# Differential attention heads: the two maps joined on VectorE, one diagonal to turn them, and a third map of 128 rows

## The edit

VectorE joins the two maps ahead of the turn: it multiplies map 1 by sign and by the ratio of the row sums and adds map 0, in place (`merged`). `turn` then takes one product with one diagonal per block of 128 keys, where it took two. The third map is treated over all 128 rows on every engine, where it was 8 rows. For the last head the order on ScalarE and VectorE is changed: the second exponential stands ahead of the split of the last turned group, and the third map's `biased` stands behind `merged`.

```diff
-        D = at("D", [P, 2, P], F32)
+        D = at("D", [P, P], F32)
...
                 for x, kb in enumerate(GROUPS[g]):
-                    for m in range(2):
-                        pe.matmul(DT[:, c0:c0 + P], maps[:, e % 2, m, kc], D[:, m, :], start=x == 0 and m == 0, stop=m == 1,
-                                  skip_group_check=True)
-                    last = pe.matmul(DT[:, c0 + P:c0 + MQ], maps[0:2 * TAIL, e % 2, 2, kc], D_tail[0:2 * TAIL, :],
-                                     start=False, stop=True, skip_group_check=True)
+                    pe.matmul(DT[:, c0:c0 + P], maps[:, e % 2, 0, kc], D[:], start=x == 0, stop=True, skip_group_check=True)
+                    last = pe.matmul(DT[:, c0 + P:c0 + MQ], maps[:, e % 2, 2, kc], D_tail[:], start=False, stop=True,
+                                     skip_group_check=True)
...
             exps(3, 0)
             late_split(0)
+            exps(3, 1)
             turned_hi(2, 2)
-            exps(3, 1)
             late_split(1)
             exps(3, 2)
...
+            def merged(e):
+
+                dve.wait_ge(de_done, 3 * e + 2)
+                dve.reciprocal(rl[:, 0:2], ls[:, 0:2]).then_inc(coef_ready, 1)
+                dve.wait_ge(coef_ready, 4 * e + 1)
+                dve.scalar_tensor_tensor(coef[:, 1:2], rl[:, 1:2], signs[:, 1:2], ls[:, 0:1], ALU.mult, ALU.mult).then_inc(coef_ready, 1)
+                dve.wait_ge(coef_ready, 4 * e + 2)
+                dve.scalar_tensor_tensor(maps[:, e % 2, 0, :], maps[:, e % 2, 1, :], coef[:, 1:2], maps[:, e % 2, 0, :],
+                                         ALU.mult, ALU.add)
+
             def diagonals(e):
...
-                for m in range(2):
-                    dve.tensor_scalar(D[:, m, :], ident, coef[:, m:m + 1], None, ALU.mult)
-                dve.tensor_scalar(D_tail[tail, :], tail_rows[tail, :], coef[tail, 2:3], None, ALU.mult).then_inc(d_ready, 1)
+                dve.tensor_scalar(D[:], ident, rl[:, 0:1], None, ALU.mult)
+                dve.tensor_scalar(D_tail[:], tail_rows, coef[:, 2:3], None, ALU.mult).then_inc(d_ready, 1)
...
                 biased(e, 2)
+                if e == 0:
+                    merged(0)
                 evacuate(FILL_DIFF[e][1])
                 if e:
                     turned_lo(e - 1, 1)
+                    merged(e)
                 evacuate(FILL_DIFF[e][2])
                 diagonals(e)
...
-            for g in range(3):
+            for g in range(2):
                 turned_lo(2, g)
-                if g == 2:
-                    late_lo(0)
                 biased(3, g)
+            late_lo(0)
+            turned_lo(2, 2)
+            merged(3)
+            biased(3, 2)
             head_out(2)
             diagonals(3)
```

More of the change, by code:

```diff
@@ L1678, in exps @@
             def exps(e, r):
-                rows = slice(0, P if r < 2 else 2 * TAIL)
                 act.wait_ge(nm_ready, 3 * e + r + 1)
-                act.activation(maps[rows, e % 2, r, :], maps[rows, e % 2, r, :], ACT.Exp, scale=SLOPES[e], bias=nm[rows, r:r + 1],
-                               accum_out=ls[rows, r:r + 1]).then_inc(de_done, 1)
+                act.activation(maps[:, e % 2, r, :], maps[:, e % 2, r, :], ACT.Exp, scale=SLOPES[e], bias=nm[:, r:r + 1],
+                               accum_out=ls[:, r:r + 1]).then_inc(de_done, 1)
             def turned_hi(e, g):
@@ L2290, in biased @@
                     dve.wait_ge(dt_full, 3 * (e - 1))
-                dve.tensor_tensor_reduce(maps[rows, e % 2, r, :], DS[r].rearrange("p a b -> p (a b)")[rows, :],
-                                         dist[rows, r // 2, :], 1.0, -3.0e38, ALU.add, ALU.max,
-                                         mx[rows, r:r + 1]).then_inc(ds_read, 1)
+                dve.tensor_tensor_reduce(maps[:, e % 2, r, :], DS[r].rearrange("p a b -> p (a b)"),
+                                         dist[:, r // 2, :], 1.0, -3.0e38, ALU.add, ALU.max,
+                                         mx[:, r:r + 1]).then_inc(ds_read, 1)
@@ L2294, in biased @@
                 dve.wait_ge(ds_read, 3 * e + r + 1)
-                dve.tensor_scalar(nm[rows, r:r + 1], mx[rows, r:r + 1], -SLOPES[e], None, ALU.mult).then_inc(nm_ready, 1)
+                dve.tensor_scalar(nm[:, r:r + 1], mx[:, r:r + 1], -SLOPES[e], None, ALU.mult).then_inc(nm_ready, 1)
+            def merged(e):
[6 more added lines that the diff above has]
+                                         ALU.mult, ALU.add)
@@ L2297, in diagonals @@
             def diagonals(e):
-                tail = slice(0, 2 * TAIL)
                 dve.wait_ge(de_done, 3 * e + 3)
[L2301 to L2305, removed]
@@ L2306, in diagonals @@
-                dve.wait_ge(coef_ready, 2 * e + 2)
+                dve.reciprocal(rl[:, 2:3], ls[:, 2:3]).then_inc(coef_ready, 1)
+                dve.wait_ge(coef_ready, 4 * e + 3)
+                dve.tensor_tensor(coef[:, 2:3], rl[:, 2:3], signs[:, 2:3], ALU.mult).then_inc(coef_ready, 1)
+                dve.wait_ge(coef_ready, 4 * e + 4)
                 dve.wait_ge(dt_full, 3 * e)
-                for m in range(2):
-                    dve.tensor_scalar(D[:, m, :], ident, coef[:, m:m + 1], None, ALU.mult)
```

## The program it belongs to

```
w_in projections -> q1|q2, k1|k2, v           (per head, 64 + 64 wide)
s_i  = q_i k_i^T * scale - slope_e * |q_pos - k_pos|,  masked
w    = softmax(s_1) - lam * softmax(s_2)
out  = w @ v                                   then rms_norm over the head
```

## The kernel as it stood

| | |
|---|---|
| median of 3 runs | 1215.23 us (1213.96 to 1215.65) |
| the profiled execution's own time | 1213.56 us |
| its span, slowest of 8 cores | 1211.8 us (1201.7 to 1211.8) |
| PE, TensorE matmul | 1153.7 us busy, 95% of the span |
| DVE, VectorE | 769.9 us, 64% |
| ACT, ScalarE | 514.6 us, 42% |
| POOL, GpSimd | 338.7 us, 28% |
| chain that ended last | PE 84%; DVE 7%; issue 3%; ACT 2%; DMA 2%; POOL 1% |
| line L1158 (products with the diagonals), x128 | 270/275/377 ns min/median/max, first start 949.8, last 1040.8 us |
| line L1160 (products with the small diagonal), x64 | 247/258/268 ns |

### One profiled run, no edit

One profiled execution on the slowest core, in us unless ns is written; L12 is line 12 of the kernel. 1 busy time (PEld: TensorE's weight loads), 2 busy tenths in 40 slices (PEclk: granted clock), 3 DMA queues, 4 the chain that ended last, 5 costly groups with the idle time before them and its releaser, 6 DMA issues.

```text
span 1211.8 us, 16042 instructions; the slowest of 8 cores (1201.7 to 1211.8 us)
## 1 busy us (share of the span) xinstructions
PE 1153.7 (95%) x6188; PEld 993.7 (82%) x6188; DVE 769.9 (64%) x1092; ACT 514.6 (42%) x881; POOL 338.7 (28%) x240
## 2 busy tenths in 40 slices
PE   6989999999999999999999889899999999889997
PEld 5668888888888888888888667789999878889996
DVE  6766666666666666666665686766664345578875
ACT  7743333333333333333332454454643223477762
POOL 0222222222332222223331267322422221212201
PEclk9989999999999999999999989899999989999998
DMA  9311111111111111111111521212112105178870
GB/s 281 121 36 52 55 56 56 52 55 52 53 52 53 52 52 53 53 53 52 53 53 44 173 74 50 88 60 68 60 43 102 42 3 205 50 261 271 266 243 19
DMA packets 48396, 106.57 MB, mean 88 GB/s; under 512 B 5696, under 2 KB 18496, under 8 KB 48192
## 3 DMA queue, kind: packets, MB, share of 16 engines
q1 hardware_dynamic: 48320, 105.54, 27.3%
HBM read 103.39 MB, written 2.13 MB: 87 GB/s over the span
## 4 chain that ended last, share of the span: by engine, by line
PE 84%; DVE 7%; issue 3%; ACT 2%; DMA 2%; POOL 1%; SPq 0%; DVEq 0%; ACTq 0%; POOLq 0%
PE ps L873 18%; PE ps L875 18%; PE ps L874 18%; PE ps L1053 12%; PE ps L1180 6%; PE ps L1181 6%; PE ps L1081 2%; DMA raw<-w_v 1%; PE ps L1158 1%; DVE x L1915 1%; PE ps L1024 1%; DVE resid L1909 1%; PE ps L1203 1%; DVE wl L2328 1%; PE ps L1160 1%
## 5 line engine op out<-in xcount | busy, mean ns | idle before, releaser
L1844 DVE TENSOR_TENSOR op_lo<-op_sum,op_hi 128x512 fp32r<-128x512 f32 x118 | 90.8, 782 | 97.5 <-POOL op_sum L2489 96.2
L873 PE MATMUL ps<-operands_a,op_hi 128*128 128x512 f32 x352 | 138.1, 392 | 9.8 <-DVE b L1873 9.8
L2495 POOL TENSOR_TENSOR hidden<-hidden,rstd 128x512 f32<-128x512 f32 x44 | 69.8, 1589 | 259.6 <-ACT hidden L1444 259.6
L874 PE MATMUL ps<-operands_a,op_hi 128*128 128x512 f32 x352 | 137.5, 391 | 0.0
L875 PE MATMUL ps<-operands_a,op_lo 128*128 128x512 f32 x352 | 137.4, 390 | 0.0
L873 PE MATMUL ps<-hidden_r,wdh 128*128 128x512 f32 x320 | 125.6, 392 | 3.2 <-DVE wdl L1879 3.2
L874 PE MATMUL ps<-hidden_r,wdh 128*128 128x512 f32 x320 | 125.4, 392 | 0.0
L875 PE MATMUL ps<-hidden_r,wdl 128*128 128x512 f32 x320 | 125.4, 392 | 0.0
L1976 DVE TENSOR_TENSOR y<-ps,y 128x1024 f32<-128x1024 f32 x72 | 87.6, 1217 | 53.7 <-PE ps L875 53.7
L1407 ACT ACTIVATE hidden<-ps 128x512 f32<-128x512 f32 x80 | 47.9, 598 | 167.9 <-PE ps L875 166.5
L1180 PE MATMUL ps<-o,wh 128*128 128x264 f32 x416 | 104.4, 289 | 6.0 <-DVE o L2401 3.7
(11 more groups left out here) (280 smaller groups left out, 2752.7 us busy)
## 6 DMA issues: line engine op xcount, KB each, us to landing
raw<-wg SPq DMA_DIRECT2D x22, 512.0 KB, 4.7
raw<-wu SPq DMA_DIRECT2D x22, 512.0 KB, 4.6
raw<-wd SPq DMA_DIRECT2D x22, 512.0 KB, 4.5
wd_raw<-wd SPq DMA_DIRECT2D x80, 128.0 KB, 2.3
a_raw<-wg SPq DMA_DIRECT2D x22, 256.0 KB, 3.9
a_raw<-wu SPq DMA_DIRECT2D x22, 256.0 KB, 4.3
op_sum<-wg SPq DMA_DIRECT2D x20, 256.0 KB, 3.7
op_sum<-wu SPq DMA_DIRECT2D x20, 256.0 KB, 2.5
```

What stands on the lines that cost most here:

```text
L873: pe.matmul(out, wa, xa, start=start, stop=False, skip_group_check=True)
L874: pe.matmul(out, wa, xb, start=False, stop=False, skip_group_check=True)
L1844: dve.tensor_tensor(op_lo[:, op_slot(op), :, :], op_fp32(c, op), op_hi[:, op_slot(op), :, :].bitcast(F32), ALU.subtract).then_inc(op_ready, 1)
L2495: pool.tensor_tensor(g, g, rstd[:, tile(t)], ALU.mult).then_inc(scaled_silu, 1)
```

## Expected

The prediction took TensorE to bound the kernel between 925 and 1045 us; -9.8 us for large products, +1 for join and new order, -1 for a shorter wait gave about -9.8, so 1205.4 us, range 1201.5 to 1210.0.

## Timing with the edit

Run time went down by 0.85%.

The changed kernel takes 1206.01 us (median of 6 runs) where the kernel before takes 1215.44 us (median of 6). The ratio is 0.9915, 95% interval [0.9888, 0.9943]: 6.9 to 13.6 us less. The profiled execution took 1203.82 us; its span on the slowest core is 1202.0 us (1190.8 to 1202.0 over the cores).

The account below looks back on a forecast made before the run.

Parts of the forecast that it names:

- TensorE sets the end in this section, and what leaves its list comes straight off: Between 925 and 1045 us: TensorE, busy for all 18.00 us from 949 to 967 us, bounds; its savings shorten the path.
- The pair of large products holds 0.61 us of a block, 0.31 each, so 9.8 us go: In the turned groups: one large product less in each of 32 blocks, 0.31 us each, 9.8 us less.
- 128 rows in place of 8 get no price, since the column count stays: Small product of each turned block: its column count is kept, so 128 rows were given no price.
- The joins of heads 0 to 2 fall into idle time: VectorE, heads 0 to 2: joins of about 1.5 us each with small operations fall into idle time.
- The last head gives back 1 us for the join and the new order: Head 3: join ahead of the third map's scores, in a chain that begins earlier; 1 us charged, new order included.
- A shorter wait at the diagonal gives back 1 us: Near 970.57 us: one large diagonal less shortens TensorE's 1.78 us wait and the low-clock stretch; 1 us back in the mean.

## Looking back

### Why the prediction was right in its time and wrong in its parts

The kernel became faster because TensorE turns the maps in 13.5 us in place of 29.2, by two causes of about equal size. Leaving out one of two large products saves 7.1 us: with the join alone, the small product still on 8 rows, the groups took 22.07 us. The small product on 128 rows saves 8.6 us: with that alone, no join, they took 20.56 us, and that kernel ran at 0.9928 [0.9899, 0.9956] of the one before. In whole time the two don't add up: the kernel with the join alone ran at 0.9948 [0.9932, 0.9965] and the changed one at 0.9915 [0.9888, 0.9943], which can't be told from the 128 rows alone. On core 4 the section of the differential heads took 130.7 us before, 122.3 us with the rows alone, 123.1 us with the join alone and 120.0 us with both: part of the turning time came back as waits and lower clock. The forecast of 1205.4 us met the 1206.01 us measured by luck: of 15.7 us less turning it saw 9.8, and it missed some 4.6 us of waits and lower clock (the balance below).

- *TensorE sets the end in this section, and what leaves its list comes straight off.* Right for heads 0 to 2: TensorE is busy for 18.00 of 18 us in head 1's stretch after as before, and on core 4 the section fell from 130.7 to 120.0 us. Not for the last head: there TensorE waited 5.6 us before and 8.1 us after, and about half of what left its list came off (below).
- *The pair of large products holds 0.61 us of a block, 0.31 each, so 9.8 us go (32 times the unrounded half, 0.305).* The term was too large: a large product behind another holds 0.22 us (7.1 us over 32 blocks). The distance between starts in the old group also held the change from 8 rows back to 128; with 128 rows throughout and two large products, the pair took 0.53 us.
- *128 rows in place of 8 get no price, since the column count stays.* This step failed. It was the larger cause. With the small product on 8 or on 64 rows among products on 128, a block takes 0.73 us; with both on 128 or both on 64 rows it takes 0.45 us. So the two changes of the row count in a block cost 0.28 us together, 0.14 each in the mean, and the kernel before made two a block. The Trainium skill states in "TensorEngine Tiling (Array Packing)", section Key Properties, that changing the tiling mode drains TensorE. The runs agree in that the change costs and not the row count (0.73 against 0.45 us). That a product on 8 or 64 rows among products on 128 makes such a change of mode is an inference, and what drains no trace here shows.
- *The joins of heads 0 to 2 fall into idle time.* Right: without the joining pass the stretches of heads 0 and 1 at full clock, and of head 2 at 0.94, are the same within 0.1 us.
- *The last head gives back 1 us for the join and the new order.* Too little. The join pass alone costs 1.2 us there, by GpSimd's slower split: with the pass left out the last stretch took 39.7 us in place of 40.9. In the last stretch 6.3 us of turning went and the stretch fell by only 3.2 us (44.1 to 40.9). TensorE's idle time there grew by 2.5 us, and 1.1 us of that went when the pass was left out; a wait of 0.97 us for a split of head 2's first group is there without the pass too. Read between starts, the four waits that grew take 3.1 us more (1.04, 0.34, 0.50 and 1.20), since the first products behind a wait also start further apart (by up to 0.25 us). That accounts for the give-back, but how much of it the new order makes isn't shown, as it wasn't tried by itself.
- *A shorter wait at the diagonal gives back 1 us.* It gave nothing. VectorE's diagonals ahead of the wait fell from 3.24 to 0.29 us, but its splits behind them grew from 0.67 and 0.32 to 1.98 and 1.38 us, and TensorE, which arrives earlier, waits 2.37 us in place of 1.78. The clock falls behind that wait as before: head 2's stretch ran at 0.91 to 0.96 over the eight cores before, and at 0.89 to 0.94 after.

The balance on core 4: 15.7 us less turning and 0.3 us less waiting at head 0; 0.6 us more wait at head 1, 2.5 us at the last head; and about 1.8 us more lost to the clock (an estimate: 0.11 of 32.5 us against 0.05 of 36.3 us). That makes 11.1 us less, and 10.7 us were measured; the start-to-start reading of the last head's waits, 0.6 us more, makes it 10.5.

### What to carry to other kernels

Read the distance between the starts of small products, and compare it with that of a like product in a uniform series: one that has fewer rows than its neighbours pays at both of its sides. Here its diagonal was padded with zero rows from 8 to 128: the block's step fell from 0.73 to 0.45 us, and VectorE's and ScalarE's passes over the third map took 1.2 us on 128 rows as on 8. When a change does two things, run each by itself even if the time came out as forecast. Time taken from the bounding engine comes back in part as waits for whatever fixed list it meets earlier; the lists of the other engines at the end of each stage show how much.

### What the runs showed of the hardware

- A change of the row count between neighbouring 32-bit products cost about 0.14 us in the mean of both ways (0.73 against 0.45 us a block), the same for 8 and 64 rows against 128. It is also seen at the ends of the group that ran on 64 rows throughout (1.43 against 1.25 us).
- A two-input pass of VectorE over 1024 elements beside a two-input pass of GpSimd lengthened the latter from 2.38 to 3.31 us, while its own time was 1.28 us. The Trainium skill, in "SBUF — State Buffer", section Who interferes with whom, has VectorE operations with two inputs in SBUF contend with GpSimd's reads there; the 0.93 us agrees in that there is such a cost.
- TensorE's granted clock fell in some cores and not in others at the same place: in the kernel with 128 rows and no join, head 2's stretch took 32.0 us at 1.00 on core 4 and 35.0 us at 0.90 on core 1, behind the same list and a wait of the same engine. In the changed kernel core 5 lost 4 us in the last stretch (44.9 us at 0.85 against 40.9 at 1.00): after the 0.97 us wait, which core 4 has too, the scores of 512 columns start 0.43 us apart at a granted clock of 0.50, the 1.2 GHz level, where they start 0.23 us apart ahead of it at the 2.4 GHz level. That is nearly half of what this change gained, and in this execution core 5 was the slowest. Timeline of TensorE on core 5:

```profile
1004.63 0.38 PE L874 MATMUL ps<-kl,qdh 64*128 64x512 f32 x1
1004.86 0.39 PE L875 MATMUL ps<-kh,qdl 64*128 64x512 f32 x1
1006.23 0.59 PE L1178 MATMUL ps<-dw,values 128*128 128x264 f32 x1 [0.97 <-DVE dw L2317]
...
1011.22 0.62 PE L875 MATMUL ps<-kh,qdl 64*128 64x512 f32 x1
1011.65 0.62 PE L873 MATMUL ps<-kh,qdh 64*128 64x512 f32 x1
```
